# Differential attention: the low products of the scores on two row halves of TensorE, for units of 1024 keys of one map

**Profiler page.** How to read it: one execution, slowest core, us unless ns; L and a number is a source line. 1 busy time by engine, 2 the same in 40 slices (tenths; PEclk the granted TensorE clock), 3 DMA queues, 4 the chain that set the end, 5 groups by cost and what they waited for, 6 DMA issues and landing times. The chain is left out here.

```text
span 3478.3 us, 46851 instructions
## 1 busy us (share of the span) xinstructions
PE 3356.4 (96%) x16952; PEld 2621.7 (75%) x16952; DVE 2013.1 (58%) x4688; ACT 1325.7 (38%) x2165; POOL 1219.7 (35%) x511
## 2 busy tenths in 40 slices
PE   7999999999999999999999997999999978999998
PEld 6888888877888888788877774666666655888887
DVE  3322312226546546556647787988888656566654
ACT  3111111113333333433423235666666655334322
POOL 3322412343333333333324334777777632000000
PEclk9999999999999999999999998999999999999999
DMA  6545544464454544534438975121221266676562
GB/s 209 179 159 179 178 151 166 174 216 154 133 167 130 171 132 127 183 122 125 141 107 275 318 258 173 49 75 54 73 66 50 73 224 220 231 239 211 191 216 78
DMA packets 317891, 554.64 MB, mean 159 GB/s; under 512 B 35421, under 2 KB 114525, under 8 KB 317662
## 3 DMA queue, kind: packets, MB, share of 16 engines
q1 hardware_dynamic: 266510, 471.26, 41.4%
q10 hardware_dynamic: 51152, 80.38, 6.4%
HBM read 382.03 MB, written 169.50 MB: 159 GB/s over the span
## 5 line engine op out<-in xcount | busy, mean ns | idle before, releaser
L731 POOL TENSOR_TENSOR glaf_w_lo<-early_raw,glaf_w_hi 128x1024 fp32r<-128x1024 f32 x140 | 346.2, 2473 | 710.9 <-ACT glaf_w_hi L705 710.9
L760 PE MATMUL glaf_dense_acc<-h_hi,glaf_w_hi 128*128 128x512 f32 x1120 | 452.0, 404 | 4.1 <-ACT glaf_dense_out L714 4.1
L760 PE MATMUL glaf_dense_acc<-h_lo,glaf_w_hi 128*128 128x512 f32 x1120 | 438.9, 392 | 0.0
L760 PE MATMUL glaf_dense_acc<-h_hi,glaf_w_lo 128*128 128x512 f32 x1120 | 436.8, 391 | 0.0
L1736 DVE CUSTOM_DVE_ANT_0 front_p<-diff_s_ps,ahead_table 128x512 f32<-128x512 f32 x544 | 346.7, 686 | 53.7 <-PE diff_s_ps L1598 52.4
L514 POOL TENSOR_TENSOR proj_w_lo<-early_raw,proj_w_hi 128x1024 fp32r<-128x1024 f32 x84 | 204.6, 2437 | 479.2 <-DVE proj_w_hi L476 479.2
L1559 POOL TENSOR_SCALAR front_p<-front_p,diff_ratio 128x1024 f32<-128x1024 f32 (+1 forms) x80 | 270.3, 3379 | 174.3 <-DVE diff_ratio L1756 174.3
L1679 ACT ACTIVATE front_p<-front_p,diff_neg_max 128x2048 f32<-128x2048 f32 (+1 forms) x160 | 278.9, 1744 | 10.1 <-DVE diff_neg_max L1746 10.0
L1622 PE MATMUL diff_oT_ps<-diff_aT,diff_v 128*128 128x512 f32 x544 | 273.8, 604 | 6.0 <-ACT diff_aT L1673 6.0
L1126 DVE COPY_PREDICATED glaf_att<-glaf_picked,glaf_att_ps 128x256 f32<-128x256 int32 x280 | 147.1, 525 | 215.3 <-PE glaf_att_ps L892 208.4
L201 PE MATMUL proj_acc<-h_hi,proj_w_hi 128*128 128x512 f32 x672 | 262.8, 391 | 0.0
(11 more groups left out here) (215 smaller groups left out, 7315.0 us busy)
## 6 DMA issues: line engine op xcount, KB each, us to landing
early_raw<-in_w_zg SPq DMA_DIRECT2D x180, 512.0 KB, 4.5
early_raw<-in_w_stream SPq DMA_DIRECT2D x80, 512.0 KB, 3.6
scratch_zg<-glaf_dense_out SPq DMA_DIRECT2D x140, 256.0 KB, 2.3
items_raw<-in_w_br SPq DMA_DIRECT2D x120, 256.0 KB, 2.9
merge_gate<-scratch_zg SPq DMA_DIRECT2D x120, 256.0 KB, 3.2
scratch_featT<-proj_out ACTq DMA_DIRECT2D x80, 256.0 KB, 2.2
items_br_hi<-scratch_item_hi SPq DMA_DIRECT2D x60, 256.0 KB, 5.9
items_br_lo<-scratch_item_lo SPq DMA_DIRECT2D x60, 256.0 KB, 6.2
```

The source lines that it names most:

```text
L731: pool.tensor_tensor(self.w_lo[:, s], self.raw[:, u % self.RAW], self.w_hi[:, s], ALU.subtract).then_inc(self.lo_split, 1)
L760: done = pe.matmul(self.acc[:, u % self.banks], a, x, start=i == 0, stop=i == self.PER - 1)
```

**Starting point.**

- time before, median of 3 runs: 3481.66 us (3478.45 to 3489.62)
- the profiled execution, its own time: 3480.1 us
- its span: 3478.3 us
- TensorE matmul busy: 96%
- TensorE weight load busy: 75%
- VectorE busy: 58%
- VectorE busy from 2300 to 2400 us, inside the differential attention: 88.30 us of 100
- granted TensorE clock there: 1.00

**Reference program.**

```python
def diff_attention(q, k, v, lam_params, g_norm, lambda_init):
    ...
    def block(inp):
        qblk, t0 = inp
        tq = t0.astype(jnp.float32) + jnp.arange(Q_BLOCK, dtype=jnp.float32)
        bias = -slopes[:, None, None] * jnp.abs(tq[:, None] - pos[None, :])
        s = jnp.einsum('ibhqd,ibhkd->ibhqk', qblk, kh) + bias
        p = jax.nn.softmax(s, axis=-1)
        a = p[0] - lam * p[1]
        return jnp.einsum('bhqk,bhkv->bhqv', a, vh)
    ...
```

**Patch.** A unit is now up to 1,024 keys of one map. Its two high products run first, one for each 512 keys, and then its two low products, each of 64 rows: the one of the first 512 keys on rows 0 to 63, the one of the second on rows 64 to 127. For that the keys of every odd block of 512 are loaded with the halves exchanged, q_low is loaded on both halves, and the zeros are gone. VectorE takes a unit in one call of 1,024 columns and makes one running maximum of it. Heads of 512 keys have units of 512 keys of one map, with one high product of 128 rows and one low product of 64 rows. A turn over 2,048 keys has four units as before. A turn over 512 keys now has two instead of one. TensorE waits for the unit two before, as it did.

```diff
--- before.py
+++ after.py
@@ -128,18 +128,16 @@
         self.q_high = m.sb("q_high", [P, 2, 2, CH], FP32R, side="right")
         self.q_low = m.sb("q_low", [P, 2, 2, CH], FP32R, side="right")
         self.k_in, self.q_in = m.sems("k_in", self.KS), m.sems("q_in", 2)
-        self.table_in, self.zeroed = m.sem("table_in"), m.sem("zeroed")
+        self.table_in = m.sem("table_in")
         self.semaphores = m.allocated
         self.featT, self.featT_lo, self.alibi = featT, featT_lo, alibi_dram[:, ALIBI_MID - (self.TMAX - P):ALIBI_MID + self.TMAX]
         self.near = slice(self.TMAX - SEQS[0], self.TMAX - P + SEQS[0])
 
-    def zero(self, pool):
-        pool.memset(self.q_low[self.HD:, :, :, :].bitcast(FP32), 0.0).then_inc(self.zeroed, 1)
-
-    def load_k(self, sp, s, h, cols):
+    def load_k(self, sp, s, h, cols, c):
+
         HD = self.HD
         for i in range(2):
-            for half, dram, first_block in ((0, self.featT, DK_BLOCK), (1, self.featT_lo, DK_BLOCK - DQ_BLOCK)):
+            for half, dram, first_block in ((c % 2, self.featT, DK_BLOCK), (1 - c % 2, self.featT_lo, DK_BLOCK - DQ_BLOCK)):
                 sp.dma_start(self.k[HD * half:HD * (half + 1), s, i].bitcast(FP32), dram[first_block + h, HD * i:HD * (i + 1), cols]).then_inc(self.k_in[s], 16)
 
     def load_q(self, sp, b, h, tok):
@@ -147,8 +145,9 @@
         for i in range(2):
             rows_of = slice(HD * i, HD * (i + 1))
             for half in range(2):
-                sp.dma_start(self.q_high[HD * half:HD * (half + 1), b, i].bitcast(FP32), self.featT[DQ_BLOCK + h, rows_of, tok]).then_inc(self.q_in[b], 16)
-            sp.dma_start(self.q_low[0:HD, b, i].bitcast(FP32), self.featT_lo[h, rows_of, tok]).then_inc(self.q_in[b], 16)
+                on = slice(HD * half, HD * (half + 1))
+                sp.dma_start(self.q_high[on, b, i].bitcast(FP32), self.featT[DQ_BLOCK + h, rows_of, tok]).then_inc(self.q_in[b], 16)
+                sp.dma_start(self.q_low[on, b, i].bitcast(FP32), self.featT_lo[h, rows_of, tok]).then_inc(self.q_in[b], 16)
 
     def load_near(self, sp):
         sp.dma_start(self.table[:, self.near], self.alibi[:, self.near]).then_inc(self.table_in, 16)
@@ -1228,7 +1227,7 @@
                 if n == N // 2:
                     ahead.load_q(sp, 0, 0, slice(0, CH))
                 if n == N // 2 + 2:
-                    ahead.load_k(sp, 0, 0, slice(0, CH))
+                    ahead.load_k(sp, 0, 0, slice(0, CH), 0)
                 if n == N // 2 + 4:
                     ahead.load_near(sp)
             store(N - 2)
@@ -1241,10 +1240,6 @@
         def _(pool):
             for u in range(dense.count):
                 dense.low(pool, u)
-                if u == dense.count // 2:
-                    pool.wait_ge(dense.lo_split, u + 1)
-                    ahead.zero(pool)
-                    pool.wait_ge(ahead.zeroed, 1)
 
         @block.tensor
         def _(pe):
@@ -1373,6 +1368,7 @@
     with ExitStack() as ctx:
         m = Mem(nc, ctx, "diff")
         HD, G, LAG, TMAX, KC, SLOTS = 64, 4, 5, max(SEQS), 512, 3
+        WIDE, PARTS = 2 * KC, 2
 
         heads = [(sum(SEQS[:g]), T, h) for g, T in enumerate(SEQS) for h in range(H)]
         groups = [(n, first + c * CH) for n, (first, T, h) in enumerate(heads) for c in range(T // CH)]
@@ -1381,6 +1377,12 @@
         TURNS = NG * G
         units = [heads[n][1] // KC for n, _ in groups]
         chunks_before = [G * sum(units[:i]) for i in range(NG + 1)]
+
+        def score_units(T):
+
+            return 2 * -(-T // WIDE)
+
+        scores_before = [G * sum(score_units(heads[n][1]) for n, _ in groups[:i]) for i in range(NG + 1)]
 
         KS = TMAX // KC
         keys = [(n, c) for n, (_, T, _) in enumerate(heads) for c in range(T // KC)]
@@ -1400,14 +1402,14 @@
         lam_in = m.sb("lam_in", [P, 2, 2, HD])
         lam_products = m.sb("lam_products", [P, 2, HD])
         lam = m.sb("lam", [P, 6])
-        mx = m.sb("mx", [P, SLOTS, 2, TMAX // KC])
+        mx = m.sb("mx", [P, SLOTS, 2, TMAX // WIDE])
         neg_max = m.sb("neg_max", [P, SLOTS, 2])
         sums = m.sb("sums", [P, 4, G, 2])
         inverse = m.sb("inverse", [P, SLOTS])
         ratio = m.sb("ratio", [P, SLOTS])
         stat = m.sb("stat", [P, 4, G])
 
-        s_ps = m.ps("s_ps", [P, 2, 2, KC])
+        s_ps = m.ps("s_ps", [P, 2, PARTS, KC])
         t_ps = m.ps("t_ps", [P, 2, G * P])
         oT_ps = m.ps("oT_ps", [P, G * P])
         n_ps = m.ps("n_ps", [P, G * P])
@@ -1456,8 +1458,9 @@
                     self.head, self.t0 = groups[self.g]
                     self.first, self.T, self.h = heads[self.head]
                     self.tile = (self.t0 - self.first) // P + self.j
-                    self.units = self.T // KC
-                    self.c0 = chunks_before[self.g] + self.j * self.units
+                    self.units = score_units(self.T)
+                    self.c0 = scores_before[self.g] + self.j * self.units
+                    self.width = min(self.T, WIDE)
                     self.opens_group = self.j == 0
                     self.opens_head = self.opens_group and self.g == first_group[self.head]
 
@@ -1487,14 +1490,14 @@
                 s, cols = n % KS, slice(first + c * KC, first + (c + 1) * KC)
                 if n >= KS:
                     old, oc = keys[n - KS]
-                    sp.wait_ge(scores_done, chunks_before[first_group[old + 1]] - heads[old][1] // KC + oc + 1)
-                ahead.load_k(sp, s, h, cols)
+                    sp.wait_ge(scores_done, scores_before[first_group[old + 1]] - score_units(heads[old][1]) + 2 * (oc // PARTS) + 2)
+                ahead.load_k(sp, s, h, cols, c)
 
             def load_q(g):
                 head, t0 = groups[g]
                 b, h = g % 2, heads[head][2]
                 if g >= 2:
-                    sp.wait_ge(scores_done, chunks_before[g - 1])
+                    sp.wait_ge(scores_done, scores_before[g - 1])
                 ahead.load_q(sp, b, h, slice(t0, t0 + CH))
 
             def load_v(head):
@@ -1581,21 +1584,24 @@
 
         @block.tensor
         def _(pe):
-            pe.wait_ge(ahead.zeroed, 1)
-
             def scores(n, c):
-                chunk = n.c0 + c
-                key, b = keys.index((n.head, c)), n.g % 2
-                if n.opens_group and n.j == 0 and c == 0:
-                    pe.wait_ge(q_in[b], 96 * (n.g // 2 + 1))
-                if n.opens_head:
-                    pe.wait_ge(k_in[key % KS], 64 * (key // KS + 1))
-                if chunk >= 2:
-                    pe.wait_ge(biased, 2 * chunk - 2)
+                unit, b = n.c0 + c, n.g % 2
+                wide, i = divmod(c, 2)
+                if n.opens_group and c == 0:
+                    pe.wait_ge(q_in[b], 128 * (n.g // 2 + 1))
+                if unit >= 2:
+                    pe.wait_ge(biased, unit - 1)
                 cols = slice(n.j * P, (n.j + 1) * P)
-                for i in range(2):
-                    pe.matmul(s_ps[:, chunk % 2, i], q_high[:, b, i, cols], k[:, key % KS, i], start=True, stop=False)
-                    done = pe.matmul(s_ps[:, chunk % 2, i], q_low[:, b, i, cols], k[:, key % KS, i], start=False, stop=True)
+                parts = range(n.width // KC)
+                for part in parts:
+                    key = keys.index((n.head, wide * PARTS + part))
+                    if n.opens_head and i == 0:
+                        pe.wait_ge(k_in[key % KS], 64 * (key // KS + 1))
+                    pe.matmul(s_ps[:, i, part], q_high[:, b, i, cols], k[:, key % KS, i], start=True, stop=False)
+                for part in parts:
+                    key = keys.index((n.head, wide * PARTS + part))
+                    on = slice(HD * part, HD * (part + 1))
+                    done = pe.matmul(s_ps[:, i, part], q_low[on, b, i, cols], k[on, key % KS, i], start=False, stop=True)
                 done.then_inc(scores_done, 1)
 
             def transposes(o, c):
@@ -1731,18 +1737,19 @@
                     dve.wait_ge(near_done, n.n - SLOTS + 1)
                     dve.wait_ge(far_done, n.n - SLOTS + 1)
                 dve.wait_ge(scores_done, n.c0 + c + 1)
-                start = TMAX - P - n.tile * P + c * KC
-                for i in range(2):
-                    dve.tensor_tensor_reduce(out=p[:, n.slot, i, c * KC:(c + 1) * KC], in0=s_ps[:, (n.c0 + c) % 2, i],
-                                             in1=table[:, start:start + KC], scale=1.0, scalar=-3.0e38, op0=ALU.add, op1=ALU.max,
-                                             accum_out=mx[:, n.slot, i, c:c + 1]).then_inc(biased, 1)
+                wide, i = divmod(c, 2)
+                start = TMAX - P - n.tile * P + wide * WIDE
+                dve.tensor_tensor_reduce(out=p[:, n.slot, i, wide * WIDE:wide * WIDE + n.width],
+                                         in0=s_ps[:, i].rearrange("p a c -> p (a c)")[:, 0:n.width],
```

(6 more changed lines are left out.)

**Forecast.** TensorE and VectorE were taken to share the bound in the turns over 2,048 keys. 19 us of VectorE's calls plus 11 us of its idle time made 30 us less, 3452 us, range 3415 to 3477.

**After the run.** The kernel now needs 1.3% more time.

| | before | after |
|---|---|---|
| median of 4 runs | 3480.07 us | 3528.28 us |
| ratio, 95% interval | | 1.0133 (1.0112 to 1.0153) |
| span of the profiled execution | 3478.3 us | 3527.9 us |
| VectorE call for scores and bias, longest group | 512 columns, 686 ns | 1024 columns, 1223 ns |
| VectorE idle behind the score matmuls, 2200 to 2700 us | 39.4 us | 75.4 us |

The kernel became 48 us slower. The times at which VectorE forms the difference of the two maps (L1759 before, L1766 after) date the stage. From the first turn over 2,048 keys to the last it takes 588.6 us before (2170.15 to 2758.77) and 627.2 us after (2179.20 to 2806.43), 38.6 us more. The 16 turns over 512 keys take 3.3 us more (69.4 us against 66.1).

What follows compares the result with a forecast made beforehand.

Steps and rivals of the forecast that it cites:

- the price of a switch: TensorE going between 128-row and 64-row products: about 0.1 us each, two a unit, 51 us in all.
- a net gain for TensorE of 10 us out of 61: TensorE's queue over 256 units: 61 us saved by pairing less 51 us for switches; up to 61 if switches hide.
- The pair itself: Two 64-row products of a unit wholly side by side save one of four matmuls, 0.24 us, at most 61 us.
- VectorE's gain: One 1024-column call takes about 1.15 us instead of 1.22 for two: 0.07 us times 256 units, some 19 us, called certain.
- the 30 us that it took: Total saving forecast: 19 us of VectorE's calls plus 11 us from its idle time.
- a share in the bound: In the turns over 2,048 keys, VectorE was said to bound jointly with TensorE, idling only 37.4 us of 500.
- The strongest way to end slower: Each switch waits out the matmul in flight, 0.15 us; 512 cost 77 us against 61 saved; about 3495 us; slower: 0.08.
- the order of units and the heads of 512 keys: Order of units stays as it was, like buffers and transfers; heads of 512 keys have nothing to pair; no cost given.

**Why the prediction was wrong.**

The forecast was 3452 us, within 3415 to 3477; the kernel took 3528.28 us, against 3480.07 before.

**The main cause.** Each unit of score products goes from 128-row matmuls to 64-row ones and back, and each passage costs TensorE 0.20 us. The pair of 64-row products saves 0.23 us and pays up to 0.40. With the low products put back to 128 rows, and the units of 1,024 keys kept, the kernel took 3492.15 us, 36 us less. With 64-row low products put alone into the kernel before, two round trips a unit, it took 200 us more, and with one round trip a unit 93 us more.

**The step that failed** was the price of a switch. The prediction took about 0.1 us, 51 us for 512 switches, and so a net gain for TensorE of 10 us out of 61. It was read in an earlier stage, on the way back only: four short 64-row products were taken to start 0.07 us apart, and the next 128-row one starts 0.20 us behind the last. The price is 0.20 us a passage: the matmuls that alternate between the row counts start 0.42 to 0.43 us apart, against 0.23. The same rows of the kernel before show it already, when the view is cut finer:

```profile
1760.35 0.60 PE L957 MATMUL glaf_otd_ps<-glaf_v,glaf_att 128*128 128x128 f32 x4
...
1760.89 0.38 PE L960 MATMUL glaf_otd_ps<-glaf_state,glaf_Q 64*128 64x128 f32 x2
...
1761.10 0.28 PE L960 MATMUL glaf_otd_ps<-glaf_state,glaf_Q 64*128 64x128 f32 x2
1761.31 0.38 PE L957 MATMUL glaf_otd_ps<-glaf_v,glaf_att 128*128 128x128 f32 x1
...
1761.52 0.50 PE L957 MATMUL glaf_otd_ps<-glaf_v,glaf_att 128*128 128x128 f32 x3
```

The four 64-row products start in two pairs, 0.21 us apart. The first 128-row product behind them starts 0.21 us after the second pair began, and the next one another 0.21 us later. In an unbroken row such products follow each other 0.11 us apart: four of them end 0.60 us after the first began (first row), and one of them at the end of a row lasts 0.28 us. Both distances around the switch are about 0.10 us too long, and the prediction counted only the first.

So a passage has two parts of about 0.10 us each. The matmul ahead of it keeps the engine longer (two high products take 0.64 us from behind the transposes, against 0.55 in the kernel with low products of 128 rows). And the distance behind its first matmul is longer too (the first of two value products takes 0.53 us until the second starts, against 0.43). The weights of that first matmul are loaded with it and not ahead of it; that this is what costs the second part is argued, not shown.

The sum over the stage comes out. From the first turn over 2,048 keys to the last the kernel before took 588.6 us, with units of 1,024 keys and 128-row low products 594.5, with both 64-row products on one row half 687.5, and with the pairs side by side, as changed, 627.2. So the round trips cost 93.0 us, the pairs give back 60.3, and the wide units cost 5.9: together the 38.6 us lost. Changing the tiling mode drains TensorE, by the Trainium skill, TensorEngine Tiling (Array Packing), Key Properties. The traces agree in that each passage costs, 0.20 us; how far the engine runs empty in it, they don't show.

**The pair itself** was forecast rightly: up to 0.24 us a unit if the two products run wholly side by side. They do: both had ended 0.49 us after the first began, one being 0.498 us long at the median, and on one row half instead they needed 0.73 us and the kernel 52 us more. The Trainium skill says that matmuls on different tiles of the array, set by their row groups, run concurrently (TensorE: Matmul & The Clock Gate, Part 3: Packing small matmuls — row/col tiling). The trace agrees, with the 0.49 us of the pair.

**VectorE's gain** had the right size and the wrong place. One call over 1,024 columns was forecast to take 1.15 us in place of 1.22 us for two, 19 us in all (0.07 us times 256 is 18). The calls do start 1.15 us apart in most places where they are back to back. But VectorE was not the limit: in the kernel before, TensorE was busy 499.99 us of the 500 from 2200 to 2700 us. So no more could be gained than TensorE gained, 10 us by the prediction's own sum, and the 30 us that it took could not come out even with its price of a switch. With the wide calls and low products of 128 rows the kernel was 9 us slower than before, not 19 us faster. That VectorE was busy nearly all the time, with 37.4 us idle in 500, was taken for a share in the bound; yet what idle time it had was spent behind the score matmuls, and it is that wait which grew, from 39.4 to 75.4 us between 2200 and 2700 us, as TensorE slowed.

**The strongest way to end slower** was priced at 3495 us: every switch waits out the matmul in flight, 0.15 us each, with TensorE as the sole limit. The direction and the sole limit were right. The size was too small, as 0.15 us stood for the 0.20 of a passage and nothing for the wide units. That a switch waits out the whole matmul in flight is not shown: the last high product ahead of a switch starts at 2301.73 and lasts 0.40 us, and the low product behind it starts at 2302.06, before that end, which is modelled. A slower kernel was given a chance of 0.08.

**Unchanged, it was said, are the order of units and the heads of 512 keys.** That hides about 9 us, which the wide units cost even with 128 rows. In the stage over 2,048 keys TensorE of that kernel waits 5.6 us in 500 for k, where it waits for none in the kernel before, and the stage takes 5.9 us more. That later loads of k are the cause of this is argued from these rows and was not tried by itself. Its 16 turns over 512 keys take 69.2 us against 66.1, and the cause of that stays open. In the changed kernel these turns have 32 round trips to 64 rows as well, with nothing to pair, which the prediction gave no price. They take 69.4 us, so the round trips are hidden there: from 2104 to 2170 us TensorE was busy 61.24 us of 66 in the changed kernel and 52.49 with low products of 128 rows.

**What to carry to other kernels.**

Pairing two half-height matmuls saves one matmul for the pair, and pays two passages for every run of such pairs between full-height ones. Here a passage was 0.20 us and a matmul over 512 columns 0.23 us, so one pair per run loses where TensorE is the limit. Over the stage a round trip cost 0.36 us and a pair gave back 0.24, so it takes at least two pairs for each round trip to gain, an estimate that no run here tried. To price it ahead, look in the timeline at whether the weight load of the first matmul behind the passage starts ahead of it or with it, and compare the start-to-start distances on both sides with the pace of an unbroken row. Cut the rows of a timeline fine enough to see each start, as a row of four matmuls hides unequal distances. And an engine that is 88% busy is not yet a limit: see for whom it waits in the rest, and whether that engine ever idles.

**What the hardware showed that was not expected.**

- A passage between 128-row and 64-row matmuls costs the same 0.20 us in either direction (starts 0.41 to 0.43 us apart against 0.23), and it does so too when every low product stays on rows 0 to 63, with nothing to run side by side.
- Over such a passage the weight load is not taken ahead: it starts at 2302.06 with its matmul, where it starts 0.23 us ahead between matmuls of 128 rows.
- Two 64-row matmuls over 512 columns that accumulate into two different blocks of PSUM run fully side by side, in 0.49 us together where one takes 0.498 at the median.
- Two 64-row matmuls on one half end 0.24 us apart, about the pace of 128-row ones. Their starts are 0.34 us apart, which holds one of the four delays of 0.10 us of a round trip.
